# A decoder step on TensorE: moving tiles strewn in chunks of 8 words at a stride of 28, weight tiles packed

**Profile.** How to read it: one execution, slowest core, us unless ns; L and a number is a source line. 1 busy time by engine, 2 the same in 40 slices (tenths; PEclk the granted TensorE clock), 3 DMA queues, 4 the chain that set the end, 5 groups by cost and what they waited for, 6 DMA issues and landing times.

```text
span 1387.7 us, 26119 instructions
## 1 busy us (share of the span) xinstructions
PE 1376.7 (99%) x10582; PEld 1359.9 (98%) x10582; DVE 894.1 (64%) x1178; ACT 665.7 (48%) x889; POOL 35.2 (3%) x70
## 2 busy tenths in 40 slices
PE   8999999999999999999999999999999999999998
PEld 8999999999999999999999999999999999999997
DVE  5555558587865885554685555585887568655544
ACT  5444446436444674444474444464454455644433
POOL 0100000000101000000000000000001000000000
PEclk9999999999999999999999999999999999999999
DMA  7655454754756555555546554547566553654551
GB/s 246 211 167 166 138 167 162 235 199 156 250 189 198 169 174 166 167 163 166 164 158 193 167 166 136 168 162 239 170 204 210 166 192 123 197 166 166 159 167 57
DMA packets 71968, 243.64 MB, mean 176 GB/s; under 512 B 8128, under 2 KB 8144, under 8 KB 71632
## 3 DMA queue, kind: packets, MB, share of 16 engines
q1 hardware_dynamic: 65376, 219.31, 49.8%
q0 software_dynamic: 5936, 22.01, 4.4%
q10 hardware_dynamic: 576, 1.18, 0.2%
HBM read 238.97 MB, written 3.50 MB: 175 GB/s over the span
## 4 chain that ended last, share of the span: by engine, by line
PE 96%; DVE 2%; issue 1%; DMA 0%; ACT 0%; DVEq 0%; ACTq 0%
PE ps L459 31%; PE ps L460 31%; PE ps L458 30%; PE ps L555 1%; PE ps L637 1%; PE ps L676 1%; PE ps L669 1%; PE ps L661 1%; PE ps L692 0%; DVE wlo L1066 0%; PE ps L490 0%; DMA raw<-in_ffn_wg 0%; PE ps L491 0%; PE ps L495 0%; PE ps L683 0%
## 5 line engine op out<-in xcount | busy, mean ns | idle before, releaser
L1066 DVE TENSOR_TENSOR wlo<-raw,whi 128x1024 fp32r<-128x1024 f32 (+1 forms) x450 | 509.5, 1141 | 296.1 <-ACT whi L771 291.8
L771 ACT CAST whi<-raw 128x1024 fp32r<-128x1024 f32 (+1 forms) x446 | 438.0, 986 | 468.1 <-PE ps L460 456.8
L458 PE MATMUL ps<-xh,whi 128*128 128x288 f32 (+1 forms) x2144 | 634.8, 296 | 1.2 <-DVE xl L1265 1.2
L459 PE MATMUL ps<-xl,whi 128*128 128x288 f32 (+1 forms) x2144 | 631.2, 294 | 0.0
L460 PE MATMUL ps<-xh,wlo 128*128 128x288 f32 (+1 forms) x2144 | 630.4, 294 | 0.0
L458 PEld LDWEIGHTS ps<-xh,whi 128*128 128x128 f32 x2144 | 404.5, 189 | 3.3 <-DVE xl L1265 1.6
L459 PEld LDWEIGHTS ps<-xl,whi 128*128 128x128 f32 x2144 | 406.5, 190 | 0.7
L460 PEld LDWEIGHTS ps<-xh,wlo 128*128 128x128 f32 x2144 | 405.5, 189 | 0.0
L458 PE MATMUL ps<-hh,whi 128*128 128x288 f32 (+1 forms) x1088 | 321.5, 295 | 0.0
L459 PE MATMUL ps<-hl,whi 128*128 128x288 f32 (+1 forms) x1088 | 319.3, 293 | 0.0
L460 PE MATMUL ps<-hh,wlo 128*128 128x288 f32 (+1 forms) x1088 | 319.1, 293 | 0.0
(11 more groups left out here) (198 smaller groups left out, 755.6 us busy)
## 6 DMA issues: line engine op xcount, KB each, us to landing
raw<-in_w_in SPq DMA_DIRECT2D x96, 512.0 KB, 4.1
raw<-in_ffn_wu SPq DMA_DIRECT2D x88, 512.0 KB, 3.8
raw<-in_ffn_wg SPq DMA_DIRECT2D x86, 512.0 KB, 3.7
raw<-in_ffn_wd SPq DMA_DIRECT2D x80, 512.0 KB, 3.6
raw<-in_w_o SPq DMA_DIRECT2D x16, 512.0 KB, 4.0
raw<-in_ffn_wd SPq DMA_DIRECT2D x16, 256.0 KB, 2.7
raw<-in_w_k_mem SPq DMA_DIRECT2D x8, 512.0 KB, 4.5
raw<-in_w_v_mem SPq DMA_DIRECT2D x8, 512.0 KB, 4.2
```

What stands on the lines that cost most here:

```text
L458: mm(out, wh, mh, start=start, stop=False)
L459: mm(out, wh, ml, start=False, stop=False)
L771: s_.copy(whi[:, s, k0:k1, :], raw[:, s, k0:k1, :]).then_inc(hi_ready, 1)
L1066: return v.tensor_tensor(out, full, high.bitcast(F32), sub)
```

**Timings so far.**

- time, median of 3: 1388.28 us (1388.23 to 1389.04)
- profiled execution, time and span: 1389.49 us, 1387.7 us
- TensorE, weight loads, VectorE, ScalarE busy: 99%, 98%, 64%, 48%
- chain that ended last, share of the span: PE 96%, DVE 2%, issue 1%
- of it the three product lines: L459 31%, L460 31%, L458 30%
- memory traffic: 243.64 MB, mean 176 GB/s

**Computes.**

```python
def _layer(x, k_mem, v_mem, conv_buf, lru_buf, h0, W):
    ...
    x = _layernorm(DN_ALPHA * x + 0.5 * _swiglu(x, ffn1_wg, ffn1_wu, ffn1_wd), ln1_g, ln1_b)
    m, new_conv, new_lru_buf, h_last = _mixer(
        ...
    x = _layernorm(DN_ALPHA * x + m, ln2_g, ln2_b)
    x = _layernorm(DN_ALPHA * x + 0.5 * _swiglu(x, ffn2_wg, ffn2_wu, ffn2_wd), ln3_g, ln3_b)

def _mixer(...):
    z = x @ w_in                       # conv, recurrent, attention inputs and three gates
    ...
    merged = g[:, :, 0] * y_conv + g[:, :, 1] * y_lru + g[:, :, 2] * y_att
    return merged @ w_o, new_conv, new_lru_buf, h_last
```

**Modification.** Four things are different. All moving tiles of the products lie in one buffer, in groups of 1024 words that hold three tiles: a tile is 36 chunks of 8 tokens at a stride of 28 words, and the three tiles of a group begin 8 words apart (4 of every 28 words stay unused). The weight tiles lie at a pitch of 256 words, without gaps. The loops of ScalarE and VectorE over the feed-forward pairs are written out in Python, since the places of the tiles are irregular; TensorE's loops stay. `g1` gets no buffer of its own but lies in `y`, with one VectorE operation moved ahead, and the low parts of one branch are computed by four operations instead of one. The early block of a stage has 296 moving columns in place of 290; the six more hold zeros and are not read.

```diff
-PITCH, SHIFT = 352, 24
+CHUNK, STEP, GROUP_WORDS = 8, 28, 1024
...
+
+
+def place(group, third):
+
+    return GROUP_WORDS * group + CHUNK * third
+
+
+XH = [place(k, 0) for k in range(8)]
+XL = [place(k, 1) for k in range(8)]
+HH = ([place(8 + k, 0) for k in range(4)] + [place(8 + k, 1) for k in range(4)] + [place(14 + k, 0) for k in range(4)]
+      + [place(k, 2) for k in range(8)] + [place(14, 2), place(15, 2)])
+HL = ([place(8 + k, 2) for k in range(4)] + [place(12 + k // 3, k % 3) for k in range(4)] + [place(14 + k, 1) for k in range(4)]
+      + [place(13, 1), place(13, 2)] + [place(18 + k // 3, k % 3) for k in range(6)] + [place(16, 2), place(17, 2)])
+GROUPS = 20
...
-        whi = sb("whi", [P, 2, 8, T], F32R)[:, :, :, 0:BC]
-        wlo = sb("wlo", [P, 2, 8, T], F32R)[:, :, :, 0:BC]
-        sb("shift", [P, SHIFT])
+        whi = sb("whi", [P, 2, 8, BC], F32R)
+        wlo = sb("wlo", [P, 2, 8, BC], F32R)
+        tiles = sb("tiles", [P, GROUPS * GROUP_WORDS], F32R)
-        xh_wide = sb("xh", [P, KD, PITCH], F32R)
-        xl_wide = sb("xl", [P, KD, PITCH], F32R)
-        xh, xl = xh_wide[:, :, 0:T], xl_wide[:, :, 0:T]
-        hh = sb("hh", [P, KF, T], F32R)
-        hl = sb("hl", [P, KF, T], F32R)
...
-        g1 = sb("g1", [P, KB, T])
+        g1 = y[:, KB:KD, :]
...
+        def strewn(places, k, n=1, first=0, end=T):
+
+            at = places[k] + STEP * (first // CHUNK)
+            dims = [[STEP, (end - first) // CHUNK], [1, CHUNK]]
+            if n > 1:
+                apart = places[k + 1] - places[k]
+                assert all(places[k + i] == places[k] + apart * i for i in range(n))
+                dims = [[apart, n]] + dims
+            whole = tiles[:, :]
+            return bass.AP(whole.tensor, whole.offset + at, [whole.ap[0]] + dims)
+
+        def chunks(v):
+
+            if len(v.shape) == 2:
+                return v.rearrange("p (c w) -> p c w", w=CHUNK)
+            return v.rearrange("p k (c w) -> p k c w", w=CHUNK)
...
-        memh, meml = hh[:, 0:KD, 0:M], hl[:, 0:KD, 0:M]
+        memh, meml = (tiles[:, at:at + KD * M].rearrange("p (k m) -> p k m", k=KD)
+                      for at in (place(8, 0), place(8, 0) + KD * M))
...
-                            last = products(ps[:, t, 0:T + 2], whi[:, s, k, c], wlo[:, s, k, c],
-                                            xh_wide[:, k, 0:T + 2], xl_wide[:, k, 0:T + 2], k == 0, k == KD - 1)
+                            last = products(ps[:, t, 0:T + CHUNK], whi[:, s, k, c], wlo[:, s, k, c],
+                                            strewn(XH, k, end=T + CHUNK), strewn(XL, k, end=T + CHUNK), k == 0, k == KD - 1)
...
             def x_tiles(k):
-                return xh[:, k, :], xl[:, k, :]
+                return strewn(XH, k), strewn(XL, k)
 
             def h_tiles(first):
-                return lambda k: (hh[:, first + k, :], hl[:, first + k, :])
+                return lambda k: (strewn(HH, first + k), strewn(HL, first + k))
...
-                        s_.copy(hh[:, bass.ds(i * 2, 2), :], hf[:, :, :]).then_inc(ffn_hi, 1)
+                        s_.copy(strewn(HH, 2 * i, 2), chunks(hf[:, :, :])).then_inc(ffn_hi, 1)
...
-                    with act.Fori(start, PAIRS_F) as i:
+                    for i in range(start, PAIRS_F):
                         pair(i, False)
...
-                        rest(hl[:, bass.ds(i * 2, 2), :], hf[:, :, :], hh[:, bass.ds(i * 2, 2), :]).then_inc(h_ready, 1)
+                        rest(strewn(HL, 2 * i, 2), chunks(hf[:, :, :]), strewn(HH, 2 * i, 2)).then_inc(h_ready, 1)
...
-                    with dve.Fori(start, PAIRS_F) as i:
+                    for i in range(start, PAIRS_F):
                         pair(i, False)
...
                     branch_y(0, i)
+                dve.wait_ge(g_tanh, l + 1)
+                od.did(v.scalar_tensor_tensor(lgb[:, :, :], g1[:, :, :], 1.0, lgb[:, :, :], add, mult))
                 od.last()
...
                 prompt_max(0)
-                dve.wait_ge(g_tanh, l + 1)
-                od.did(v.scalar_tensor_tensor(g1[:, :, :], g1[:, :, :], 1.0, lgb[:, :, :], add, mult))
-                od.last()
-                od.did(v.tensor_tensor(lgb[:, :, 0:TP], g1[:, :, 0:TP], t1[:, :, 0:TP], mult))
-                v.tensor_tensor(tokens(lgb), tokens(g1), samples(t1, LS, LG_, 0, TS), mult).then_inc(b_full, 1)
+                od.did(v.tensor_tensor(lgb[:, :, 0:TP], lgb[:, :, 0:TP], t1[:, :, 0:TP], mult))
+                v.tensor_tensor(tokens(lgb), tokens(lgb), samples(t1, LS, LG_, 0, TS), mult).then_inc(b_full, 1)
...
-                        v.scalar_tensor_tensor(hl[:, KB:2 * KB, :], lgb[:, :, :], 0.5, hh[:, KB:2 * KB, :].bitcast(F32),
-                                               mult, sub).then_inc(b_ready, 1)
+                        for k in range(KB, 2 * KB):
+                            v.scalar_tensor_tensor(strewn(HL, k), chunks(lgb[:, k - KB, :]), 0.5,
+                                                   strewn(HH, k).bitcast(F32), mult, sub).then_inc(b_ready, 1)
```

More of the change, by code:

```diff
@@ L168, in hybrid_decoder_step, with extra @@
         pool = sb("pool", [P, POOL_WORDS])
+        def strewn(places, k, n=1, first=0, end=T):
[11 more added lines that the diff above has]
+            return v.rearrange("p k (c w) -> p k c w", w=CHUNK)
+        def extra(places, first, n):
+            whole = tiles[:, :]
+            at = places[0] + STEP * (T // CHUNK) + first
+            return bass.AP(whole.tensor, whole.offset + at, [whole.ap[0], [places[1] - places[0], KD], [1, n]])
         def view(at, *dims):
@@ L232, in hybrid_decoder_step @@
         raw_first = view(a, 2, T + 2); a += 2 * (T + 2)
-        memh, meml = hh[:, 0:KD, 0:M], hl[:, 0:KD, 0:M]
+        memh, meml = (tiles[:, at:at + KD * M].rearrange("p (k m) -> p k m", k=KD)
+                      for at in (place(8, 0), place(8, 0) + KD * M))
+        zeros = tiles[:, place(19, 0):place(19, 0) + BC]
+        assert KD * M * 2 <= GROUP_WORDS * 4 and KD == len(XH) and KF == len(HH) and KB == 4
         ps = ctx.enter_context(nc.psum_tensor("ps", [P, 8, 512], F32))
@@ L246, in hybrid_decoder_step @@
         mem_in, pts_in, sts_in, bd_in = sem("mem_in"), sem("pts_in"), sem("sts_in"), sem("bd_in")
-        consts, bd_zero = sem("consts"), sem("bd_zero")
+        consts, bd_zero, extra_zero = sem("consts"), sem("bd_zero"), sem("extra_zero")
         mem_hi, mem_lo = sem("mem_hi"), sem("mem_lo")
@@ L405, in _ @@
             pool_e.wait_ge(bd_zero, 1)
+            for places in (XH, XL):
+                g.tensor_copy(extra(places, 0, CHUNK),
+                              bd[:, 0, 0, 0:KD * CHUNK].rearrange("p (k w) -> p k w", w=CHUNK)).then_inc(extra_zero, 1)
+            pool_e.wait_ge(extra_zero, 2)
             pool_e.wait_ge(x_ready, KD)
@@ L454, in _ @@
             for cols in (8,) * WARM_NARROW + (BC,) * WARM_WIDE:
-                mm(ps[:, 7, 0:cols], hh[:, KF - 1, 0:P], hh[:, KF - 1, 0:cols], start=True, stop=True)
+                mm(ps[:, 7, 0:cols], zeros[:, 0:P], zeros[:, 0:cols], start=True, stop=True)
             def products(out, wh, wl, mh, ml, start, stop):
@@ L489, in first_blocks @@
                         c = slice(t * P, (t + 1) * P)
-                        mm(out, whi[:, s, k, c], xh[:, k, :], start=k == 0, stop=False)
-                        mm(out, wlo[:, s, k, c], xh[:, k, :], start=False, stop=False)
+                        mm(out, whi[:, s, k, c], strewn(XH, k), start=k == 0, stop=False)
+                        mm(out, wlo[:, s, k, c], strewn(XH, k), start=False, stop=False)
                     if (s, k) == (0, 0):
@@ L494, in first_blocks @@
                     for t in range(2):
-                        last = mm(ps[:, 2 * s + t, 0:T], whi[:, s, k, t * P:(t + 1) * P], xl[:, k, :],
+                        last = mm(ps[:, 2 * s + t, 0:T], whi[:, s, k, t * P:(t + 1) * P], strewn(XL, k),
                                   start=False, stop=k == KD - 1)
@@ L731, in _ @@
                     if i == 0:
-                        pe.wait_ge(b_ready, l + 1)
+                        pe.wait_ge(b_ready, KB * (l + 1))
                     project(1, i)
@@ L785, in _ @@
                 act.wait_ge(x_in[c], 16)
-                s_.copy(xh[:, p, :], x[:, p, :]).then_inc(xh_ready, 2)
+                s_.copy(strewn(XH, 2 * c, 2), chunks(x[:, p, :])).then_inc(xh_ready, 2)
             for (k0, k1), full in zip(halves(KD), (second_in, raw_full[1][1])):
@@ L863, in squares @@
                         if j == 0:
-                            s_.copy(xh_wide[:, :, T:T + 2], gains(l, ln)).then_inc(gy_hi, 1)
+                            if q == 0:
+                                act.wait_ge(extra_zero, 2)
+                            s_.copy(extra(XH, 0, 2), gains(l, ln)).then_inc(gy_hi, 1)
                         for k in (2 * j, 2 * j + 1):
@@ L869, in gained @@
                     g = ROWS[f"ln{ln + 1}_g"] + k
```

(42 more changed lines are left out.)

**Predicted.** The prediction took TensorE to bound the kernel through the distance between product starts. From 1388.3 us it took 74 for closer products and added 1 for loops, reused buffer and cut operation: 1315 us, range 1285 to 1392.

**Effect.** Faster: a run takes 3.2% less time than it did.

The kernel after takes 1345.15 us (median of 4, 1344.16 to 1346.42), the one before 1388.66 us: a ratio of 0.968, 95% interval 0.9668 to 0.9692. It is 43.5 us faster.

The account below looks back on a forecast made before the run.

Parts of the forecast that it names:

- What bounds the kernel: TensorE's three product lines: TensorE holds the chain for 96% of the span, so the distance between two product starts counts.
- The size of the term: TensorE's 9696 products: 11.5 ns excess each, 112 us; about two thirds, 7.6 ns per product, goes: 74 us.
- The step behind that size: TensorE's products: 11.5 to 12 ns extra each whatever the length, something done once per product, like reading 128 weight words.
- the rival: TensorE's moving reads stumble at each of 36 chunks, 7.5 ns per product: 1462 us; milder, 1398 us; chance of slower 0.19.
- What would stay hidden: VectorE and ScalarE, busy 64% and 48%: a few per cent more from chunked writes hidden; loops, reused buffer, cut operation 1 us.

**Why the prediction had the direction right and the size too large.**

- **What bounds the kernel: right.** The forecast was that the distance between two products decides. The mean distance fell from 131.2 to 126.7 ns, the sum over some 9900 distances from 1300.0 to 1254.9 us, and the kernel by 43.5 us, from 1388.66 to 1345.15. Other matmuls took 57.1 us before and 57.0 after.
- **The main cause** is the walk of TensorE's moving reads through the buffer, 8 words at a stride of 28, at a good place to the weight tiles. With TensorE running alone, side-by-side words at the old distance of 24 words from the weight tile took 131.7 ns per product, and chunks of 8 at a stride of 28, placed as in the new layout, took 126.7: the two numbers of the full kernels. Both parts are needed. Side-by-side words at the new places took 131.6 to 133.3 ns, and the same chunks begun 20 words from the weight tile took 133.3. With the stride alone set to 24 the changed kernel took 1417.1 us, 134.1 ns per product. With its buffer of moving tiles alone moved 24 words it took 1362.4 us, 17 more.
- **The size of the term: wrong.** The prediction took 11.5 ns of excess over 288 periods of 2.4 GHz and let two thirds of it go, 7.6 ns and 74 us; nothing measured stood behind the two thirds. What went was 4.5 ns on the mean and 45 us. The best walks of both runs with TensorE alone stop at 126.7 ns, 6.7 above 120; nothing that was tried with 288 columns went below. With 8 weight columns in place of 128 the 126.7 stayed, so the length of the weight load is not what holds them there; what these 6.7 ns are stays open. The time of 1315 us was 30 us too low, inside the stated range.
- **The step behind that size: wrong.** The prediction read the excess as something done once per product, such as the read of the next 128 weight words, because 256 and 288 columns both had about 12 ns of it. With TensorE alone and words side by side it was 13.3 ns with 256 columns, 11.7 with 288 and 20.0 with 512: neither the same for each product nor in proportion to its columns. And with only 8 weight columns side-by-side words at the old distance of 24 still took 130.0 ns, so that of the 4.9 ns between the old and the new layout about 3.3 (130.0 to 126.7) belong to the moving walk and 1.6 (131.6 to 130.0) to its meeting with the weight read. This split is rough: with 8 weight columns four side-by-side offsets gave 129.3 to 131.4, and at the offset 0, where 128 weight columns took 131.6, nearly all of the difference would fall to the walk. The part of the step that held is that the relative place counts: it was worth 17 us in the full kernel.
- **The price of short runs: the rival named a danger of other strides.** It was that chunks of 8 words make the moving reads stumble, 1462 us. At a stride of 28 or 32 and a good place they read faster than side-by-side words, at 24 and 36 slower (133.3, and 135.8 or 133.6 in two runs), at 40 and 64 much slower (153.3 and 157.3 ns). The time is a matter of stride and place, and not of chunking as such.
- **What would stay hidden did.** Chunked writes cost VectorE and ScalarE nothing: 894.1 and 665.7 us busy before, 894.2 and 665.2 after. The sum of the longer distances behind products, where waits show, went from 21.3 to 23.4 us; the 2 us lie near the 1 us that was set for loops, reused buffer and cut operation, which were not tried one by one.
- **Packing the weights is no gain by itself.** With only that made in the kernel before it took 1396.6 us, 7 more: there the distance between weight and moving tile is 24 and 56 words in turn and no longer always 24, and with TensorE alone these took 131.7 and 133.3 ns. Whether the full kernel would have gained as much with the weights left unpacked was not run; with TensorE alone the new walk took 126.7 ns over weights at the old pitch too.

The row that stands for the best spacing is 126.7 ns at the granted clock of 1.00. The Trainium skill, in "TensorE: Matmul & The Clock Gate", section "Back-to-back issue gap", gives the columns over 2.4 plus 2.5 ns as the gap of an isolated matmul on a warm array, an estimate of 122.5 ns for 288 columns. Here each matmul has its weight load beside it, and no layout came nearer than 4.2 ns; the measurement decides. The Trainium skill, in "Advanced Engine Details and Errata", section "SBUF Cachelines", speaks of lines of 16 bytes and of a penalty where accesses change lines without enough hits in each. Chunks of 8 words that start at a multiple of 4 fill two lines each at every stride from 24 to 64, yet took 126.7 to 157.3 ns; the lines alone do not order these walks.

**What to carry to other kernels.**

When TensorE is the chain and its products lie further apart than their columns explain, measure the layouts of the moving operand with TensorE alone, dozens in one program, before touching the kernel: the 126.7 and 133.3 ns of two strides there were 126.7 and 134.1 in the full kernel. Take the stride from that measurement and not from a rule, keep the moving tiles at a place to the weight tiles that was measured to be good, and test a shift of a few words, since 24 of them were worth 17 us.

**What was not expected.**

- Reading 8 words and jumping 20 is faster for TensorE than reading on: 126.7 against 130.0 to 134.8 ns for the same 288 columns. But it holds only at some places: begun 20 or 52 words from the weight tile the same walk took about 133 ns.
- Strides that differ by 8 words are 27 ns apart (32: 126.7, 40: 153.3), weights of 8 or 128 columns alike; chunks of 4 words at a stride of 14 took 191.1 ns, chunks of 16 at 56 took 131.1. What in the memory sets this order was not found.
- At the start of both kernels products of 288 columns lie exactly 240 ns apart, which is 288 periods of 1.2 GHz, the lower of the array's two levels, with no excess in either layout; it appears only at 2.4 GHz.
- With the weights as the moving operand at 256 columns a product took 119.8 ns in the new layout and 117.7 in the old one. Moving the tile buffer by 24 words gave the 117.7 back with the weights still packed, so the same shift that cost the 288-column products 17 us helped these.
